# Attention of a two-layer encoder on one core: small sums by GpSimd, row sums ahead of a copy, first scores and exponents ahead of the last bank of a projection

## The chip, the cores and the metric

The kernel runs on one core of a Trainium2 chip. A core has five engines that run their own instruction streams and wait for each other by semaphores: TensorE (matmul, and beside it the loads of its weights), VectorE, ScalarE, GpSimd and SyncE, which here only issues DMAs. The metric is the time of one execution in microseconds (us), as the device measures it; the median of several executions is taken.

## The reference

Two layers work on a sequence of 1024 tokens (a grid of 16 rows and 64 columns) with 1024 features, in float32. One projection makes q, k, v (512 features each), z and x_c. The part that matters here is the attention of 8 heads of 64 features: every token looks at a window of 8 rows and 16 columns of its neighbours, with a bias for each offset, and its result is normed head by head before it goes, with two other mixers, through an output projection:

```
sc = einsum(q_row, k_band) * HEAD_DIM ** -0.5
p  = softmax(sc + bias)
o  = einsum(p, v_band)
mix = head_rms_norm(concat[o, gmlp, fourier], head_norm_g)   # y * rsqrt(mean(y*y) + EPS), per head
x  = x + mix @ w_out
x  = x + (silu(h @ w_gate) * (h @ w_up)) @ w_down            # h = rms_norm(x)
```

The kernel doesn't divide the exponents by their sum. With s for that sum and o for the sum of exponents times v, the normed head is o * rsqrt(mean(o*o) + EPS*s*s), which is the same.

## The kernel before

Float32 products are made from two halves: every operand is split into a high part (a rounded copy by ScalarE) and a low part (the rest, by VectorE or, for the weights of the attention half, by GpSimd: `piece_lo`, line 655), and a product is three matmuls: high by high, high by low, low by high (`split3`, lines 1789 to 1791).

The order of work on each engine is written out by hand, as one stream per engine; an instruction that waits holds up all that stands behind it on its engine. Within a layer the projections of x_c, z, v, q and k come first, in eight PSUM banks each. The k projection is the last. It goes through four feature tiles for all banks, and then finishes bank after bank, 0 to 7, with twelve matmuls each. VectorE scales a full bank (`k_raw`, line 1338), ScalarE makes the high part (`k_hi`, line 917), VectorE the rest (`k_lo`, `key_rest`, line 1333).

Then comes the attention loop. The tokens are cut into 8 tiles of 128 queries (8 rows by 16 columns), each with 384 keys. A tile has 8 heads, so there are 64 heads t; a step i of the loop takes heads 2i and 2i+1. For each pair TensorE makes scores (line 1937); VectorE adds the bias and takes the negative maximum (the logits, line 1362); ScalarE takes the exponent, in place, and sums it into the buffer `SUM`, which has room for two tiles (`probs`, line 932); TensorE turns the probabilities (line 1951); VectorE copies the even head and ScalarE the odd head out of PSUM (lines 1372 and 944); TensorE multiplies with v (values, line 1970). TensorE's stream runs in step i: scores i, values i-2, the turns of heads 2i-2 and 2i-1, and in the first eight steps the turn of a batch of the other two mixers (line 2010), which waits for the last scaled k bank.

The norm of a tile lies a tile later between these: VectorE copies the heads (line 1385), TensorE turns them to tokens (line 1985), ScalarE squares (line 956), VectorE sums rows of 64 (line 1400), and it makes EPS*s*s (line 1395) and the variance (line 1404); GpSimd raises the variance to the power -1/2 (line 682), VectorE scales (line 1409), TensorE turns back (line 1992), ScalarE copies the result out (line 961). ScalarE's exponent of the first head of a tile waits until the sums of the tile two before it, in the same half of `SUM`, have been squared (`o_eps`):

```
                    if t >= 16 and t % 8 == 0:
                        act.wait_ge(o_eps, l * 8 + t // 8 - 1)
```

GpSimd's stream in this stage holds one power for each tile and, after those of tiles 2, 4, 5 and 6, the low parts of weight pieces 18 to 22 of the output projection. ScalarE makes the high parts of these pieces at the ends of steps 14, 27, 30, 33 and 34 (line 743):

```
                    if t in (2, 4, 5, 6):
                        piece_lo(l, {2: 18, 4: 19, 5: 20, 6: 21}[t])
```

The sync queue loads the bias tables; the first load into the second bias buffer waits for the last rest of k, and further biases and rows of v stand behind it.

Of the kernel before, what the change touches and what calls it, by code (L numbers as in the profile page):

```python
# [27 lines left out]
P = 128  # L28
# [4 lines left out]
DH = 64  # L33
# [120 lines left out]
def build(nc, x, win, wout, wom, wg, wu, wd, bias, wsp, bsp, lng, lnb, gmix, ghead, gffn, gfin,  # L154
          tw, bd, ident, out):
    ctx = ExitStack()
    with ctx:
# [487 lines left out]
        def _(pool):  # L645
# [17 lines left out]
            for l in range(DEPTH):  # L663
                piece_lo(l, 2 if l else 3)
                pool.wait_ge(rt_var, l + 1)
                nc.gpsimd.tensor_tensor(RT[:, :], RT[:, :], NHALF[:, 0:8], ALU.pow).then_inc(rt_made, 1)
                for p in (3, 4, 5, 6, 7, 8)[not l:]:
                    piece_lo(l, p)
                pool.wait_ge(ln_var, l + 1)
                nc.gpsimd.tensor_tensor(LR[:, :], LR[:, :], NHALF[:, 0:8], ALU.pow).then_inc(ln_rstd, 1)  # L670
                for p in (14, 15, 9, 10, 12, 11):
                    piece_lo(l, p)
                for n in range(2):
                    pool.wait_ge(hs_var, l * 2 + n + 1)
# [30 lines left out]
        def _(act):  # L705
# [152 lines left out]
            for l in range(DEPTH):  # L858
# [55 lines left out]
                nc.scalar.activation(JUNK[:, :], EPS_T[:, :], ACT.Exp)  # L914
                for b in range(8):
                    act.wait_ge(k_raw, l * 8 + b + 1)
# [11 lines left out]
                def probs(t):  # L928
                    act.wait_ge(l_made, l * 64 + t + 1)
                    if t >= 16 and t % 8 == 0:  # L930
                        act.wait_ge(o_eps, l * 8 + t // 8 - 1)
                    nc.scalar.activation(L[:, t % 4, :], L[:, t % 4, :], ACT.Exp, scale=-1.0,
                                         bias=NM[:, t % 4:t % 4 + 1],
                                         accum_out=SUM[:, (t // 8) % 2, t % 8:t % 8 + 1]).then_inc(p_made, 1)

                for i in range(41):
                    if i < 32:
                        probs(2 * i)
# [6 lines left out]
                    if i < 32:  # L945
                        probs(2 * i + 1)
# [119 lines left out]
        def _(dve):  # L1066
# [152 lines left out]
            for l in range(DEPTH):  # L1219
# [115 lines left out]

                for b in range(8):
                    dve.wait_ge(acc_full, l * 40 + 32 + b + 1)
# [13 lines left out]
                for i in range(39):  # L1351
                    if i < 32:
                        for t in (2 * i, 2 * i + 1):
                            tile, h = divmod(t, 8)
                            dve.wait_ge(s_full, l * 64 + t + 1)
                            if t >= 4:
                                dve.wait_ge(pt_full, l * 64 + t - 3)
                            if h % 4 == 0:
                                dve.wait_ge(bias_landed[BIAS_BUF[tile]][h // 4], l * 48 + 16 * BIAS_NTH[tile])
                            dve.sem_inc(dve_passed, 1)  # L1360

                            nc.vector.tensor_tensor_reduce(
                                L[:, t % 4, :], B[t % 2][:, 0:NKEY], BIAS[BIAS_BUF[tile]][:, h, :], -1.0, 3e38,
                                ALU.add, ALU.min, NM[:, t % 4:t % 4 + 1]).then_inc(l_made, 1)
                    if i == 0:
                        key_rest(7)
                    if 1 <= i < 33:
# [19 lines left out]
                    if 7 <= i < 39 and i % 4 == 3:  # L1387
                        tile = (i - 7) // 4
                        s = SUM[:, tile % 2, :]
                        dve.wait_ge(p_made, l * 64 + 8 * tile + 8)  # L1390
                        if tile:
                            dve.wait_ge(o_norm, l * 8 + tile)
                        else:
                            dve.wait_ge(hs_norm, l * 2 + 2)
                        nc.vector.scalar_tensor_tensor(out=S2[:, :], in0=s, scalar=EPS, in1=s, op0=ALU.mult,
                                                       op1=ALU.mult).then_inc(o_eps, 1)
                    if i >= 8 and i % 4 == 0:
                        tile = (i - 8) // 4
                        dve.wait_ge(o_sq, l * 8 + tile + 1)
                        nc.vector.tensor_reduce(SS[:, 0:HA], B[4 + tile % 2][:, :].rearrange("p (h d) -> p h d", d=DH),  # L1400
                                                AX_X, ALU.add).then_inc(o_red, 1)
                        dve.wait_ge(o_eps, l * 8 + tile + 1)
                        dve.wait_ge(o_red, l * 8 + tile + 1)
                        nc.vector.scalar_tensor_tensor(out=SS[:, 0:HA], in0=SS[:, 0:HA], scalar=1.0 / DH,
                                                       in1=S2[:, :], op0=ALU.mult, op1=ALU.add).then_inc(o_var, 1)
                    if i >= 9 and i % 4 == 1:
                        tile = (i - 9) // 4
                        dve.wait_ge(o_rstd, l * 8 + tile + 1)
                        nc.vector.tensor_tensor(OT[:, :, :], B[6 + tile % 2][:, :].rearrange("p (h d) -> p h d", d=DH),
                                                SR[:, 0:HA].rearrange("p (h a) -> p h a", a=1)  # L1410
                                                .to_broadcast([P, HA, DH]), ALU.mult).then_inc(o_norm, 1)
# [347 lines left out]
        def _(pe):  # L1759
# [33 lines left out]
            for l in range(DEPTH):  # L1793
# [47 lines left out]
                def project(g, bank_free, order=BANKS):  # L1841
# [80 lines left out]
                project(4, lambda n, b: pe.wait_ge(q_raw, l * 8 + BANKS.index(b) + 1), range(8))  # L1922

                def scores(i):
# [9 lines left out]
                    for n, (qs, ks) in enumerate(((QH, KH_), (QH, KL), (QL, KH_))):  # L1934
                        for e in range(2):
# [5 lines left out]
                            if n == 2:  # L1941
                                mm.then_inc(s_full, 1)

# [94 lines left out]
                for i in range(33):  # L2038
                    if i < 32:
# [264 lines left out]
```

## Time and profile before

| | |
|---|---|
| median of 3 runs | 2086.79 us (2086.12 to 2088.03) |
| the profiled execution | 2087.66 us, its span 2085.9 us |
| busy: TensorE | 2062.2 us, 99% |
| busy: VectorE | 1447.4 us, 69% |
| busy: ScalarE | 834.5 us, 40% |
| busy: GpSimd | 222.1 us, 11% |
| attention stage of the first layer | from about 229.8 to 329 us of the span |

The span is the profiled stretch of that one execution. Engine names in the rows are PE (TensorE's matmuls), PEld (its weight loads), DVE (VectorE), ACT (ScalarE), POOL (GpSimd) and SP. A matmul's end is modelled, so TensorE's busy share hides short pauses; the starts of its weight loads show them. A row of the timeline gives the start and the length in us, the engine, the line, what is written from what, and in brackets the idle time of that engine just before it, with what ended it.

### The profile page before, as it was taken

How to read it: one execution, taken by the hardware profiler on the slowest of the kernel's cores; microseconds unless marked ns; L12 is line 12 of the kernel's file. 1: busy time of each engine (PE TensorE's matmuls, PEld its weight loads, DVE VectorE, ACT ScalarE, POOL GpSimd, SP SyncE). 2: the span in 40 equal slices, each digit the busy share in tenths (PEclk: the TensorE clock that was granted, in tenths of full speed). 3: DMA queues.
4: the chain of work that ended last, by engine and by line, in shares of the span. 5: the costliest groups of instructions: out<-in, count | busy, mean ns of one | idle time of the engine just before them, and what ended most of it. 6: DMA issues, size and time to landing. Idle time of an engine off the chain costs nothing.

```text
span 2085.9 us, 27897 instructions
## 1 busy us (share of the span) xinstructions
PE 2062.2 (99%) x10372; PEld 1703.3 (82%) x10372; DVE 1447.4 (69%) x2356; ACT 834.5 (40%) x1464; POOL 222.1 (11%) x103
## 2 busy tenths in 40 slices
PE   8999999999999999999999999999999999999998
PEld 7888778887888888888888887788878888888887
DVE  6414784788877777787843237747888777777877
ACT  5221573452333333444612217734433333334443
POOL 1322024300000000000023300332000000000000
PEclk9999999999999999999999999999999999999999
DMA  5122433314433236633221314441253333384333
GB/s 182 61 90 62 141 104 116 107 65 149 156 101 104 99 106 247 211 96 96 77 75 61 99 43 142 143 141 46 86 172 132 101 102 101 114 295 127 100 97 122
DMA packets 108694, 243.49 MB, mean 117 GB/s; under 512 B 11536, under 2 KB 16528, under 8 KB 108304
## 3 DMA queue, kind: packets, MB, share of 16 engines
q1 hardware_dynamic: 94688, 213.39, 31.7%
q10 hardware_dynamic: 13872, 28.31, 3.8%
q8 instruction: 84, 1.38, 0.3%
q14 instruction: 50, 0.41, 0.1%
HBM read 190.81 MB, written 50.86 MB: 116 GB/s over the span
## 4 chain that ended last, share of the span: by engine, by line
PE 92%; DVE 5%; issue 1%; ACT 1%; DMA 1%; ACTq 0%; POOL 0%; DVEq 0%
PE bank L1789 28%; PE bank L1791 27%; PE bank L1790 27%; PE bank L1970 2%; PE bank L1951 2%; PE bank L1937 2%; DVE s_lo L1181 1%; DVE t_lo L1451 0%; PE bank L1992 0%; PE bank L1885 0%; DMA w_g<-in_wg 0%; PE bank L1896 0%; PE bank L1895 0%; PE bank L1914 0%; PE bank L1985 0%
## 5 line engine op out<-in xcount | busy, mean ns | idle before, releaser
L1789 PE MATMUL bank<-t_hi,s_hi 128*128 128x512 f32 (+1 forms) x1336 | 517.6, 387 | 1.7 <-DVE hid_g L1564 0.7
L1790 PE MATMUL bank<-t_lo,s_hi 128*128 128x512 f32 (+1 forms) x1336 | 516.4, 387 | 0.0
L1791 PE MATMUL bank<-t_hi,s_lo 128*128 128x512 f32 (+1 forms) x1336 | 516.4, 387 | 0.0
L1789 PEld LDWEIGHTS bank<-t_hi,s_hi 128*128 128x128 f32 x1336 | 250.9, 188 | 55.4 <-DVE hid_g L1564 1.5
L1791 PEld LDWEIGHTS bank<-t_hi,s_lo 128*128 128x128 f32 x1336 | 250.9, 188 | 50.8
L1790 PEld LDWEIGHTS bank<-t_lo,s_hi 128*128 128x128 f32 x1336 | 250.9, 188 | 50.6
L655 POOL TENSOR_TENSOR w_lo<-w_raw,w_hi 128x1024 fp32r<-128x1024 f32 x65 | 161.2, 2490 | 962.0 <-ACT w_hi L743 820.2
L1789 PE MATMUL bank<-b_hi,s_hi 128*128 128x512 f32 x528 | 206.0, 390 | 0.1
L1791 PE MATMUL bank<-b_hi,s_lo 128*128 128x512 f32 x528 | 205.5, 389 | 0.0
L1790 PE MATMUL bank<-b_lo,s_hi 128*128 128x512 f32 x528 | 205.4, 389 | 0.0
L1789 PE MATMUL bank<-h_hi,w_hi 128*128 128x512 f32 x512 | 201.1, 393 | 0.0
L1791 PE MATMUL bank<-h_hi,w_lo 128*128 128x512 f32 x512 | 199.4, 389 | 0.0
L1790 PE MATMUL bank<-h_lo,w_hi 128*128 128x512 f32 x512 | 199.3, 389 | 0.0
L779 ACT ACTIVATE s_hi<-w_u 128x512 fp32r<-128x512 f32 x142 | 89.6, 631 | 222.7 <-PE bank L1791 174.4
L779 ACT ACTIVATE s_hi<-w_down 128x512 fp32r<-128x512 f32 x154 | 97.3, 632 | 197.1 <-PE bank L1791 194.9
L1181 DVE TENSOR_TENSOR s_lo<-w_down,s_hi 128x512 fp32r<-128x512 f32 x154 | 107.4, 698 | 73.0 <-ACT s_hi L779 72.9
L779 ACT ACTIVATE s_hi<-w_g 128x512 fp32r<-128x512 f32 x142 | 89.5, 630 | 162.5 <-PE bank L1791 102.0
L1789 PE MATMUL bank<-w_hi,h_hi 128*128 128x512 f32 (+1 forms) x384 | 137.6, 358 | 9.0 <-DVE h_lo L1076 8.8
L1790 PE MATMUL bank<-w_lo,h_hi 128*128 128x512 f32 (+1 forms) x384 | 136.7, 356 | 0.0
L1791 PE MATMUL bank<-w_hi,h_lo 128*128 128x512 f32 (+1 forms) x384 | 136.7, 356 | 0.0
L743 ACT ACTIVATE w_hi<-w_raw 128x1024 fp32r<-128x1024 f32 x67 | 70.1, 1057 | 128.9 <-DMA w_raw<-in_win 107.0
L1789 PEld LDWEIGHTS bank<-b_hi,s_hi 128*128 128x128 f32 x528 | 99.1, 188 | 21.1 <-issue 0.9
(222 smaller groups left out, 3242.2 us busy)
## 6 DMA issues: line engine op xcount, KB each, us to landing
w_g<-in_wg SPq DMA_DIRECT2D x44, 512.0 KB, 3.7
w_u<-in_wu SPq DMA_DIRECT2D x44, 512.0 KB, 4.4
t_raw<-hidden_t SPq DMA_DIRECT2D x88, 256.0 KB, 2.6
bias<-in_bias SPq DMA_DIRECT2D x24, 768.0 KB, 5.2
w_raw<-in_win SPq DMA_DIRECT2D x34, 512.0 KB, 4.0
t_raw<-hidden_b SPq DMA_DIRECT2D x66, 256.0 KB, 2.6
hidden_b<-hid_g SPq DMA_DIRECT2D x60, 256.0 KB, 2.0
hidden_t<-hid_x SPq DMA_DIRECT2D x44, 256.0 KB, 2.0
```

The lines of the kernel that those rows point to most:

```text
L655: nc.gpsimd.tensor_tensor(WL[s][:, :], WR[s][:, :], WH[s][:, :], ALU.subtract).then_inc(w_ready, 1)
L743: nc.scalar.activation(WH[s][:, :], WR[s][:, :], ACT.Copy).then_inc(w_hi, 1)
L779: nc.scalar.activation(SH[q % W_RING][:, :], weight_block(q), ACT.Copy).then_inc(s_hi, 1)
L1181: nc.vector.tensor_tensor(SL[q % W_RING][:, :], weight_block(q), SH[q % W_RING][:, :], ALU.subtract)\
L1789: nc.tensor.matmul(bank, lh, rh, start=start, stop=False)
L1790: nc.tensor.matmul(bank, lh, rl, start=False, stop=False)
L1791: return nc.tensor.matmul(bank, ll, rh, start=False, stop=stop)
L1937: mm = nc.tensor.matmul(B[e][:, 0:NKEY].rearrange("p (r c) -> p r c", c=KC), qs[hp, c, q0:q0 + P], grid(ks[hp, c, :])[:, 4 * rr:4 * rr + K ...
L1951: mm = nc.tensor.transpose(B[2 + t % 2][:, n * P:(n + 1) * P], L[:, t % 4, n * P:(n + 1) * P], IDENT[:, :])
L1970: mm = nc.tensor.matmul(B[4 + tile % 2][e * DH:(e + 1) * DH, c * P:(c + 1) * P], VB[j % 2][:, rr + n, h * DH:(h + 1) * DH], PT[:, h % 4, n ...
```

## The change

Four things are done. First, in the k projection the scores of step 0 are put between the sixth and the seventh matmul of the last bank's twelve; VectorE makes the two logits of step 0 ahead of the scaling of the last bank, and ScalarE the two exponents ahead of its high part. Second, the square of the sums and the variance go from VectorE to GpSimd, as two plain operations ahead of the power. Third, the factors are drawn elsewhere for this: the square of ScalarE takes the scale (64*EPS)**-0.5 and the last scaling takes EPS**-0.5, so that EPS and 1/64 fall out of the small operations. Fourth, VectorE's row sum of a tile goes ahead of the copy of the even head in its step; it now waits for the power of the tile before.

```
 # GpSimd
                 for t in range(8):
+                    pool.wait_ge(p_made, l * 64 + 8 * t + 8)
+                    if t:
+                        pool.wait_ge(o_var, l * 8 + t)
+                    nc.gpsimd.tensor_tensor(S2[:, :], SUM[:, t % 2, :], SUM[:, t % 2, :], ALU.mult).then_inc(o_eps, 1)
+                    pool.wait_ge(o_eps, l * 8 + t + 1)
+                    pool.wait_ge(o_red, l * 8 + t + 1)
+                    nc.gpsimd.tensor_tensor(SS[:, 0:HA], SS[:, 0:HA], S2[:, :], ALU.add).then_inc(o_var, 1)
                     pool.wait_ge(o_var, l * 8 + t + 1)
                     nc.gpsimd.tensor_tensor(SR[:, 0:HA], SS[:, 0:HA], NHALF[:, 0:HA], ALU.pow).then_inc(o_rstd, 1)
                     if t in (2, 4, 5, 6):
 # ScalarE
+                for b in range(8):
+                    if b == 7:
+                        probs(0)
+                        probs(1)
+                    act.wait_ge(k_raw, l * 8 + b + 1)
+                    nc.scalar.activation(KH_[...], KR_[...], ACT.Copy).then_inc(k_hi, 1)
...
-                    if i < 32:
+                    if 0 < i < 32:
                         probs(2 * i)
...
-                        nc.scalar.activation(B[4 + tile % 2][:, :], B[6 + tile % 2][:, :],
-                                             ACT.Square).then_inc(o_sq, 1)
+                        nc.scalar.activation(B[4 + tile % 2][:, :], B[6 + tile % 2][:, :], ACT.Square,
+                                             scale=(DH * EPS) ** -0.5).then_inc(o_sq, 1)
 # VectorE
                 for b in range(8):
+                    if b == 7:
+                        logits(0)
+                        logits(1)
                     dve.wait_ge(acc_full, l * 40 + 32 + b + 1)
...
                     if i == 0:
                         key_rest(7)
+                    if i >= 8 and i % 4 == 0:
+                        tile = (i - 8) // 4
+                        dve.wait_ge(o_sq, l * 8 + tile + 1)
+                        if tile:
+                            dve.wait_ge(o_rstd, l * 8 + tile)
+                        else:
+                            dve.wait_ge(hs_norm, l * 2 + 2)
+                        nc.vector.tensor_reduce(SS[:, 0:HA], B[4 + tile % 2][...], AX_X, ALU.add).then_inc(o_red, 1)
                     if 1 <= i < 33:
                         t = 2 * (i - 1)
...
-                        nc.vector.scalar_tensor_tensor(out=S2[:, :], in0=s, scalar=EPS, in1=s, op0=ALU.mult,
-                                                       op1=ALU.mult).then_inc(o_eps, 1)
...
-                        nc.vector.scalar_tensor_tensor(out=SS[:, 0:HA], in0=SS[:, 0:HA], scalar=1.0 / DH,
-                                                       in1=S2[:, :], op0=ALU.mult, op1=ALU.add).then_inc(o_var, 1)
...
-                        nc.vector.tensor_tensor(OT[:, :, :], B[6 + tile % 2][...], SR[...], ALU.mult).then_inc(o_norm, 1)
+                        nc.vector.scalar_tensor_tensor(out=OT[:, :, :], in0=B[6 + tile % 2][...],
+                            scalar=EPS ** -0.5, in1=SR[...], op0=ALU.mult, op1=ALU.mult).then_inc(o_norm, 1)
 # TensorE
                         for k in range(4, KT_D):
+                            if g == 4 and b == 7 and k == 6:
+                                scores(0)
                             mm = product(k, b)
...
-                    if i < 32:
+                    if 0 < i < 32:
                         scores(i)
```

## Rows read from the trace of the kernel before

**Rows 1.** The page, busy us, share of the span and instructions of TensorE and others.

```profile
PE 2062.2 (99%) x10372; PEld 1703.3 (82%) x10372; DVE 1447.4 (69%) x2356; ACT 834.5 (40%) x1464; POOL 222.1 (11%) x103
```

**Rows 2.** Waits of weight loads, 229 to 345 us: us, times, longest.

```profile
PEld bank L1937 <- DVE minus_max L1362: 3.6, 8, 0.9
```

**Rows 3.** Timeline at the end of the k projection.

```profile
229.83 0.19 PEld L1937 LDWEIGHTS bank<-k_hi,q_hi 64*128 64x128 f32 x2 [0.35 <-issue]
...
229.94 0.69 DVE L1338 SCALAR_TENSOR_TENSOR k_raw<-bank,rstd_mix 128x512 f32<-128x512 f32 x1 [0.64 <-PE bank L1791]
...
230.75 0.42 PEld L2010 LDWEIGHTS bank<-ident,xc_tok 128*128 128x128 f32 x4 [0.44 <-issue]
...
230.86 0.56 DVE L1362 CUSTOM_DVE_ANT_0 logits<-bank,bias 128x384 f32<-128x384 f32 x1 [0.22 <-PE bank L1937]
...
231.96 0.19 PEld L1937 LDWEIGHTS bank<-k_hi,q_hi 64*128 64x128 f32 x2 [0.79 <-DVE minus_max L1362]
```

**Rows 4.** Timelines of ScalarE, VectorE and weight loads, steps 8 to 11.

```profile
252.18 0.58 ACT L956 ACTIVATE bank<-bank 128x512 f32<-128x512 f32 x1
...
253.46 0.56 DVE L1372 COPY probs_t<-bank 128x384 f32<-128x384 f32 x1 [0.65 <-PE bank L1951]
...
254.60 0.68 DVE L1400 TENSOR_REDUCE head_ss<-bank 128x8 f32<-128x512 f32 x1
255.39 0.17 DVE L1404 SCALAR_TENSOR_TENSOR head_ss<-head_ss,exp_sum_sq 128x8 f32<-128x8 f32 x1
255.61 0.56 DVE L1362 CUSTOM_DVE_ANT_0 logits<-bank,bias 128x384 f32<-128x384 f32 x1
...
256.71 0.18 PEld L1937 LDWEIGHTS bank<-k_hi,q_hi 64*128 64x128 f32 x2 [0.84 <-DVE minus_max L1362]
...
259.49 0.18 PEld L1937 LDWEIGHTS bank<-k_hi,q_hi 64*128 64x128 f32 x2 [0.17 <-issue]
```

**Rows 5.** The same in step 18 and in steps 24 and 25.

```profile
277.39 0.18 PEld L1937 LDWEIGHTS bank<-k_hi,q_hi 64*128 64x128 f32 x2 [0.30 <-DVE minus_max L1362]
...
294.74 0.55 DVE L1362 CUSTOM_DVE_ANT_0 logits<-bank,bias 128x384 f32<-128x384 f32 x1
...
295.36 0.56 DVE L1372 COPY probs_t<-bank 128x384 f32<-128x384 f32 x1
...
296.31 0.65 PEld L1970 LDWEIGHTS bank<-probs_t,v_band 128*64 128x64 f32 x12 [0.25 <-issue]
```

**Rows 6.** Timelines of ScalarE, GpSimd, VectorE and weight loads, steps 28 to 30.

```profile
305.62 0.60 ACT L932 ACTIVATE logits<-logits,minus_max 128x384 f32<-128x384 f32 x1
...
305.80 2.37 POOL L655 TENSOR_TENSOR w_lo<-w_raw,w_hi 128x1024 fp32r<-128x1024 f32 x1 [7.29 <-ACT w_hi L743]
...
306.81 0.66 PEld L1970 LDWEIGHTS bank<-probs_t,v_band 128*64 128x64 f32 x12 [0.47 <-issue]
...
306.90 1.28 DVE L1404 SCALAR_TENSOR_TENSOR head_ss<-head_ss,exp_sum_sq 128x8 f32<-128x8 f32 x1
...
309.19 0.19 PEld L1937 LDWEIGHTS bank<-k_hi,q_hi 64*128 64x128 f32 x2 [0.91 <-DVE minus_max L1362]
```

**Rows 7.** Groups of GpSimd's instructions: busy us, mean ns, idle before.

```profile
L682 POOL TENSOR_TENSOR head_rstd<-head_ss,minus_half 128x8 f32<-128x8 f32 x16 | 26.2, 1638 | 196.5 <-DVE head_ss L1404 196.3
...
L700 POOL TENSOR_TENSOR rstd_tok_ffn<-rstd_tok_ffn,minus_half 128x2 f32<-128x2 f32 x2 | 1.4, 696 | 17.2 <-DVE rstd_tok_ffn L1127 17.2
...
L648 POOL MEMSET eps<- 128x1 f32 x1 | 0.1, 100 | 0.0
```

**Rows 8.** First matmul; stretches: us, PE busy (matmuls), others; third from last the clock.

```profile
8.82 0.55 PE L1789 MATMUL bank<-w_hi,h_hi 128*128 128x256 f32 x1 [8.82 <-DVE h_lo L1076]
...
9.00:13.00 4.00, 4.00 (x19) 1.00 1.04 399
14.00:18.00 4.00, 4.00 (x36) 1.00 0.55 220
...
2078.00:2079.00 1.00, 0.00 (x0) 0.00 (x0) 1.00 (x5) 0.00 (x0) 0.70 (x1) 0.84 0.80 267
```

More of the change, by code:

```diff
@@ L914, in _, with probs @@
                 nc.scalar.activation(JUNK[:, :], EPS_T[:, :], ACT.Exp)
+                def probs(t):
+                    act.wait_ge(l_made, l * 64 + t + 1)
+                    if t >= 16 and t % 8 == 0:
+                        act.wait_ge(o_eps, l * 8 + t // 8 - 1)
+                    nc.scalar.activation(L[:, t % 4, :], L[:, t % 4, :], ACT.Exp, scale=-1.0,
+                                         bias=NM[:, t % 4:t % 4 + 1],
+                                         accum_out=SUM[:, (t // 8) % 2, t % 8:t % 8 + 1]).then_inc(p_made, 1)
                 for b in range(8):
+                    if b == 7:
+                        probs(0)
+                        probs(1)
                     act.wait_ge(k_raw, l * 8 + b + 1)
@@ L926, in mixed_hi @@
                                              scale=GH[:, k:k + 1]).then_inc(mix_hi, 1)
[L928 to L934, printed above, removed]
                 for i in range(41):
-                    if i < 32:
+                    if 0 < i < 32:
                         probs(2 * i)
@@ L1334, in key_rest, with logits @@
                                             KH_[:, b // 2, half(b % 2)], ALU.subtract).then_inc(k_lo, 1)
+                def logits(t):
+                    tile, h = divmod(t, 8)
+                    dve.wait_ge(s_full, l * 64 + t + 1)
+                    if t >= 4:
+                        dve.wait_ge(pt_full, l * 64 + t - 3)
+                    if h % 4 == 0:
+                        dve.wait_ge(bias_landed[BIAS_BUF[tile]][h // 4], l * 48 + 16 * BIAS_NTH[tile])
+                    dve.sem_inc(dve_passed, 1)
+                    nc.vector.tensor_tensor_reduce(
+                        L[:, t % 4, :], B[t % 2][:, 0:NKEY], BIAS[BIAS_BUF[tile]][:, h, :], -1.0, 3e38,
+                        ALU.add, ALU.min, NM[:, t % 4:t % 4 + 1]).then_inc(l_made, 1)
                 for b in range(8):
+                    if b == 7:
+                        logits(0)
+                        logits(1)
                     dve.wait_ge(acc_full, l * 40 + 32 + b + 1)
@@ L1352, in _ @@
                     if i < 32:
[L1353 to L1364, printed above, removed]
+                        if i:
+                            logits(2 * i)
+                            logits(2 * i + 1)
                     if i == 0:
                         key_rest(7)
+                    if i >= 8 and i % 4 == 0:
[5 more added lines that the diff above has]
+                            dve.wait_ge(hs_norm, l * 2 + 2)
+                        nc.vector.tensor_reduce(SS[:, 0:HA], B[4 + tile % 2][:, :].rearrange("p (h d) -> p h d", d=DH),
+                                                AX_X, ALU.add).then_inc(o_red, 1)
                     if 1 <= i < 33:
@@ L1386, in _ @@
                             .then_inc(o_copied, 1)
[L1387 to L1394, printed above, removed]
-                        nc.vector.scalar_tensor_tensor(out=S2[:, :], in0=s, scalar=EPS, in1=s, op0=ALU.mult,
-                                                       op1=ALU.mult).then_inc(o_eps, 1)
[L1397 to L1403, printed above, removed]
-                        nc.vector.scalar_tensor_tensor(out=SS[:, 0:HA], in0=SS[:, 0:HA], scalar=1.0 / DH,
-                                                       in1=S2[:, :], op0=ALU.mult, op1=ALU.add).then_inc(o_var, 1)
                     if i >= 9 and i % 4 == 1:
@@ L1408, in _ @@
                         dve.wait_ge(o_rstd, l * 8 + tile + 1)
-                        nc.vector.tensor_tensor(OT[:, :, :], B[6 + tile % 2][:, :].rearrange("p (h d) -> p h d", d=DH),
-                                                SR[:, 0:HA].rearrange("p (h a) -> p h a", a=1)
-                                                .to_broadcast([P, HA, DH]), ALU.mult).then_inc(o_norm, 1)
+                        nc.vector.scalar_tensor_tensor(
+                            out=OT[:, :, :], in0=B[6 + tile % 2][:, :].rearrange("p (h d) -> p h d", d=DH),
+                            scalar=EPS ** -0.5, in1=SR[:, 0:HA].rearrange("p (h a) -> p h a", a=1)
+                            .to_broadcast([P, HA, DH]), op0=ALU.mult, op1=ALU.mult).then_inc(o_norm, 1)
                     if i == 37:
@@ L1921, in _ @@
                 project(3, lambda n, b: pe.wait_ge(mb_made if n < 4 else mc_made, l * 4 + n % 4 + 1))
-                project(4, lambda n, b: pe.wait_ge(q_raw, l * 8 + BANKS.index(b) + 1), range(8))
                 def scores(i):
@@ L1942, in scores @@
                                 mm.then_inc(s_full, 1)
+                project(4, lambda n, b: pe.wait_ge(q_raw, l * 8 + BANKS.index(b) + 1), range(8))
                 def turn_probs(t):
@@ L2038, in _ @@
                 for i in range(33):
-                    if i < 32:
+                    if 0 < i < 32:
                         scores(i)
```

## The prediction

> **What bounds the kernel now.** I read the page first: TensorE is busy for 99% of the span [rows 1], so only a stretch in which it waits can give anything back. Then the waits of TensorE's weight loads, cut to the attention stage of the first layer. There the reader is to see one row: the scores, which wait for VectorE's logits, 3.6 us in 8 waits [rows 2]. That is nearly all that this change can win in a layer, and 0.17 us of each wait is the pause that scores show when they wait for nothing (259.49) [rows 4]. Then the timeline of that stage, engine by engine. Away from those waits the attention loop runs at TensorE's own pace, and whatever makes another engine late there is paid in full. Both layers have this stage, so each term counts twice.
>
> A step is called i here, as in the loop; t is a head of a tile, 2i and 2i+1 in step i.
>
> **The first scores ahead of the last bank.** Before, the scores start at 229.83, VectorE scales the last k bank at 229.94, the first batch turn starts at 230.75, once that bank is scaled, and scores 1 at 231.96, once both logits are made [rows 3]. So TensorE has two gaps, 0.44 and 0.79 us long. After, six scores matmuls stand six products before the end of the projection. They cost there what they cost before, 0.48 us of loads (229.83 to the gap at 230.31) and the 0.25 that values wait behind scores [rows 5], and by the pause of 0.35 at the change from the projection some 0.2 us more. So the bank ends about 0.95 us later and is scaled at 230.9. The logits are then done: they start 1.03 us after the scores, as from 229.83 to 230.86, so at about 229.5 and 230.0, before the bank is full. But the turn waits for the scaled bank, 0.81 us behind the start of the scaling (229.94 to 230.75): 231.7. Nothing is left to lie in that gap, since the scores that filled it have gone ahead. The second gap closes, the first grows to 1.0 us. Scores 1 follow the turn by 0.42 and the pause of 0.17: 232.3 instead of 231.96. I take **+0.3** us; the bounds are −0.9 (both gaps go) and +0.5. The exponents ahead of the last high copy of k cost ScalarE nothing, since it waits there for the scaled bank. VectorE's last rest of k now waits for that copy, with the logits of step 1 queued behind it; they wait for scores 1 anyway. The sync queue's loads of the second bias wait for that rest: some 0.4 us later, with the loads of the third tile and of the next v rows behind them. VectorE showed no wait for a bias, so I cost it at nothing; uncovered it would be those 0.4 us.
>
> **Row sums ahead of the copy, two small operations off VectorE.** In step 8, the first with a row sum, VectorE stands idle for 0.65 us before the copy at 253.46, while ScalarE's squares are done at 252.76; the row sum follows at 254.60, the logits at 255.61, and scores 10 wait until 256.71, 0.84 us [rows 4]. After, the sum (0.68 us) fits into the idle time, the logits come 0.9 us earlier, and TensorE keeps its pace: **−0.67** (0.84 less the 0.17 of any switch). Scores 18 waited 0.30, of which **−0.13** goes [rows 5].
>
> In steps 12, 16, 20 and 24 no such idle time is there. In step 24 the second logits start at 294.74 and the copy at 295.36, and values 23 start at 296.31 at TensorE's pace, 0.95 us behind the copy's start [rows 5]. In the timeline VectorE starts an instruction 0.07 to 0.08 us ahead of the recorded end of the one before, if it waits for nothing. So after the change the sum starts 0.48 us behind the logits, at 295.22, and the copy 0.60 us behind the sum, at 295.82; with its 0.56 us it ends at 296.38, and the values follow some 0.05 us later: 296.43. That is +0.12 us in each of four steps, **+0.5**, between 0 and 0.8.
>
> The work saved in the other tiles (0.17 us for a sum of variance [rows 4]) lies beside TensorE's pace and gives nothing more. The scaling of the tokens with two multiplications instead of one keeps its shape; a scalar_tensor_tensor of that size takes 0.69 us [rows 3], and GpSimd's answer is there earlier. The scale in ScalarE's square is free.
>
> **GpSimd's queue, the step that decides.** Square, sum and power of a tile now stand in GpSimd's queue, behind the weight piece that the tile before it issues. In step 28 the exponent for t = 56 overwrites the sums of tile 5 and so waits for the square of tile 5; this wait was there before, and VectorE had made that square in step 27. Now it is GpSimd's, behind the subtraction of piece 19. That one can't start before ScalarE's high part of the piece, the instruction just ahead of t = 56: it runs from 305.80 for 2.37 us, while t = 56 started at 305.62 [rows 6]. So the order is fixed: high part, GpSimd's 2.37 us, square, exponent. No row shows a small product on GpSimd. A power of 8 columns takes 1.64 us and one of 2 columns 0.70, so about 0.16 us a column and 0.38 us without any; a memset of one column takes 0.10 [rows 7]. I bound the square by 0.10 and 0.40 and take 0.25, nearer to neither. Then t = 56 starts at about 308.5, 2.9 us late. Queued behind it on ScalarE are the copy for t = 55, which values 27 wait for, the exponent of t = 57 and all of step 29. From t = 56 to values 27 it was 1.19 us (305.62 to 306.81), so values 27 start at 309.7. TensorE was ready at 306.59 (its gap of 0.47 is 0.22 over the usual 0.25), so it stands for 3.1 us.
>
> What that replaces: values 27 had waited 0.22 us, and scores 30 waited until 309.19 [rows 6], because VectorE's sum of variance took 1.28 us, to the end of GpSimd's piece. That stall goes. Without its wait of 0.74 (0.91 less 0.17) scores 30 follow values 27 by 1.64 us, so they start at 311.3: **+2.1** us, between 1.9 and 2.3 if the wait binds, −0.96 if it does not. TensorE stays behind by this to the end of the layer; the wait of values 30, which ScalarE makes with piece 20, stays as it was.
>
> [...]
>
> **The end of the layer.** For tile 7 GpSimd's sum takes the place of VectorE's on a chain that TensorE waits for. It costs 0.10 to 0.40 us [rows 7] and saves the 0.17 of rows 4: **+0.1**, between −0.1 and +0.3.
>
> Sum of a layer: 0.3 − 0.67 − 0.13 + 0.5 + 2.1 + 0.1 = 2.2 us; two layers 4.4.
>
> **The clock.** A gap of 3.1 us is longer than any other inside the kernel: the longest now in the attention is 0.9. At the end, in a microsecond without a matmul behind a few small ones, the granted clock has a mean of 0.84: it falls to the low level of 1.2 GHz within it. At the start, after 8.82 us of idle, matmuls come at the low pace, 19 in the 4 us from 9, and 36 in those from 14, though the clock column reads 1.00 there [rows 8]. So the low level, once there, lasted 4.2 to 5.2 us of work and cost 1 − 19/36 = 0.47 of it, about 2.3 us. If the gap in step 28 lets the clock fall, 0 to 2.3 us follow in each layer, less what the wait of values 30 then covers. I take **+1.0** a layer, 2.0 in all. The Trainium skill, TensorE: Matmul & The Clock Gate, Part 1, has the array return to the low level after idle and leave it after sustained work; by it the sum is 6.4 us where the gap counts as idle and 4.4 where it does not.
>
> **The rivals.** (A, forecast) The stall comes and the clock falls: 2087.66 + 6.4 = 2094.1 us for the profiled execution. Its span is 2085.9, and it lay 0.87 above the median of 2086.79; in terms of the median 2093.2, from 2091.5 to 2095.5. (B) The stall comes and the clock holds, as it did through gaps of 0.9 us: +4.4, 2091.2. Against it speaks the fall at the end; for it, that dense work stands on both sides of this gap. (C) The other side: the wait at t = 56 does not bind, because the square of tile 5 finds GpSimd free. Then step 28 gives 0.96 a layer instead of taking 2.1: 0.3 − 0.67 − 0.13 + 0.5 − 0.96 + 0.1 = −0.9, two layers −1.8, 2085.0. It decides from the point where piece 19 ends before t = 56 is due; rows 6 speak against it, since the piece starts later than the exponent did. (D) The start pays as written, −0.9 instead of +0.3, with the stall and no fall of the clock: 4.4 − 2.4 = +2.0, 2088.8; the turn's wait for the scaled bank speaks against it.
>
> **How the numbers follow.** A 0.5, B 0.32, C 0.12, D 0.06. A measurement of this kernel can tell about 0.2%, 4.2 us: faster is below 2082.6, slower above 2091.0. A is slower but for 0.03; B lies on the bound, half and half; C is within, with 0.04 faster, where the start pays or the copies cost nothing as well; D is half within and half faster, where its stall is short. That makes slower 0.63, within 0.30, faster 0.07. The predicted time is A's, 2093.2. The range takes in B and D and A's upper end with the clock's bound: 2088 to 2096.5; it leaves out C and a clock that stays low longer.
>
> **What would show it.** In the profile of the changed kernel, step 28 of both layers: GpSimd's small product right behind the subtraction of piece 19, ScalarE idle for almost 3 us before it, and weight loads of the values with a gap of about 3 us. A granted clock below 1.00 within the 5 us behind it tells A from B. At the start, one gap of 1.0 us before the first batch turn and none before scores 1; at scores 10 no wait; values 11, 15, 19 and 23 each 0.1 us late behind VectorE's copy. The prediction is wrong if t = 56 starts with no wait, or if the attention stage grows by less than 1 us a layer.

## The result and the profile after

The changed kernel takes 2094.32 us (median of 7 executions, 2093.98 to 2095.19), the kernel before, measured again beside it, 2087.59. The ratio is 1.0034, 95% interval 1.0024 to 1.0043: slower by 6.7 us. The prediction had 2093.2 us, and 2094.1 for the profiled execution. That one took 2094.2, with a span of 2092.3 us, 6.4 longer.

The page's first part, in answer to [rows 1]: VectorE has 11 us less to do, GpSimd 6 us more in 32 more instructions, and TensorE is busy for 99% as before.

```profile
PE 2064.4 (99%) x10372; PEld 1704.4 (81%) x10372; DVE 1436.6 (69%) x2324; ACT 836.1 (40%) x1464; POOL 228.3 (11%) x135
```

Step 28 of the first layer, in answer to [rows 6]; timelines of ScalarE, GpSimd and the weight loads. Here the scores are L1947, the values L1982, the exponent L927, the weight pieces L750 and L655, the small square L684.

```profile
304.05 1.04 ACT L750 ACTIVATE w_hi<-w_raw 128x1024 fp32r<-128x1024 f32 x1
...
305.17 2.36 POOL L655 TENSOR_TENSOR w_lo<-w_raw,w_hi 128x1024 fp32r<-128x1024 f32 x1 [7.93 <-ACT w_hi L750]
307.49 0.20 POOL L684 TENSOR_TENSOR exp_sum_sq<-exp_sum 128x8 f32<-128x8 f32 x1
...
307.78 0.61 ACT L927 ACTIVATE logits<-logits,minus_max 128x384 f32<-128x384 f32 x1 [2.69 <-POOL exp_sum_sq L684]
...
308.39 0.47 ACT L955 ACTIVATE probs_t<-bank 128x384 f32<-128x384 f32 x1
...
308.98 0.66 PEld L1982 LDWEIGHTS bank<-probs_t,v_band 128*64 128x64 f32 x12 [3.28 <-issue]
...
311.28 0.29 PEld L1947 LDWEIGHTS bank<-k_hi,q_hi 64*128 64x128 f32 x2 [0.33 <-issue]
...
314.87 0.19 PEld L1947 LDWEIGHTS bank<-k_hi,q_hi 64*128 64x128 f32 x2 [0.17 <-issue]
```

This is read from the bottom of a chain of four: TensorE stands for 3.28 us ahead of values 27 (308.98), because the copy of head 55 that they need (308.39) stands on ScalarE behind exponent t = 56, and ScalarE stood for 2.69 us ahead of that exponent, whose releaser is named: GpSimd's small square. That took 0.20 us, but it started only at 307.49, behind 2.36 us of piece 19. The gap's own row says "issue", not the releaser; the chain is seen on the other engines.

What the gap did to the clock, in stretches; the columns are the length, the busy time and instructions of PE, PEld, DVE, ACT and POOL, the granted clock (1.00 is 2.4 GHz), the DMA share and GB/s:

```profile
306.00:309.00 3.00, 0.02 (x2) 0.03 (x1) 1.05 (x5) 1.22 (x4) 2.84 (x4) 1.00 0.00 0
309.00:310.00 1.00, 0.99 (x13) 0.83 (x14) 0.00 (x0) 1.00 (x4) 0.68 (x1) 0.88 0.00 0
310.00:313.00 3.00, 3.00 (x16) 2.23 (x17) 1.33 (x3) 1.62 (x5) 0.00 (x0) 0.50 0.03 5
313.00:314.00 1.00, 1.00 (x15) 0.83 (x12) 0.87 (x4) 0.57 (x2) 0.00 (x0) 0.92 0.00 0
```

The granted clock is still 1.00 in the idle microseconds; it falls to 0.50 (1.2 GHz) after work has come back, stays there for over 3 us, and returns.

The other places, in answer to [rows 3 to 5]: the start (k_raw is L1366, the first batch turn L2022), scores 10, values 23, values 30, and the last turn of tokens (L2004).

```profile
226.71 0.69 DVE L1366 SCALAR_TENSOR_TENSOR k_raw<-bank,rstd_mix 128x512 f32<-128x512 f32 x1 [0.64 <-PE bank L1801]
...
230.39 0.69 DVE L1366 SCALAR_TENSOR_TENSOR k_raw<-bank,rstd_mix 128x512 f32<-128x512 f32 x1 [0.36 <-PE bank L1801]
...
231.19 0.42 PEld L2022 LDWEIGHTS bank<-ident,xc_tok 128*128 128x128 f32 x4 [1.28 <-issue]
231.78 0.19 PEld L1947 LDWEIGHTS bank<-k_hi,q_hi 64*128 64x128 f32 x2 [0.17 <-issue]
...
255.83 0.19 PEld L1947 LDWEIGHTS bank<-k_hi,q_hi 64*128 64x128 f32 x2 [0.17 <-issue]
...
295.70 0.64 PEld L1982 LDWEIGHTS bank<-probs_t,v_band 128*64 128x64 f32 x12 [0.36 <-DVE probs_t L1400]
...
318.10 0.66 PEld L1982 LDWEIGHTS bank<-probs_t,v_band 128*64 128x64 f32 x12 [0.60 <-DVE probs_t L1400]
...
332.12 0.42 PEld L2004 LDWEIGHTS bank<-ident,att_tok 128*128 128x128 f32 x4 [0.49 <-DVE att_tok L1418]
```

At the start one gap of 1.28 us (1.0 in the prediction) stands where there were 0.44 and 0.79; scores 10 no longer wait; values 23 wait 0.11 more for VectorE's copy; values 30 wait 0.60 as before. The row of values 30 names VectorE's copy, but that had ended at 317.57; ScalarE's copy of the odd head, held up by its high part of piece 20, ended at 317.98, just ahead of them.

### The profile page after: what moved, and what is told of

Its sections match the earlier page's. It is cut to its first block, busy times and chain, and to the rows that moved or that the text cites. A ratio compares the mean times of both kernels' runs of the same rounds, so it can differ in the third digit from the quotient of the medians.

```text
span 2092.3 us, 27911 instructions
## 1 busy us (share of the span) xinstructions
PE 2064.4 (99%) x10372; PEld 1704.4 (81%) x10372; DVE 1436.6 (69%) x2324; ACT 836.1 (40%) x1464; POOL 228.3 (11%) x135
## 4 chain that ended last, share of the span: by engine, by line
PE 91%; DVE 5%; issue 2%; ACT 1%; DMA 1%; POOL 0%; ACTq 0%; DVEq 0%; POOLq 0%
PE bank L1799 27%; PE bank L1801 27%; PE bank L1800 27%; PE bank L1982 2%; PE bank L1963 2%; PE bank L1947 2%; DVE s_lo L1192 1%; DVE t_lo L1461 0%; PE bank L1897 0%; PE bank L2004 0%; PE bank L2022 0%; PE bank L1908 0%; PE bank L1907 0%; PE bank L1926 0%; POOL head_rstd L689 0%
## 5 line engine op out<-in xcount | busy, mean ns | idle before, releaser
L655 POOL TENSOR_TENSOR w_lo<-w_raw,w_hi 128x1024 fp32r<-128x1024 f32 x65 | 161.4, 2495 | 969.3 <-ACT w_hi L750 827.7
L750 ACT ACTIVATE w_hi<-w_raw 128x1024 fp32r<-128x1024 f32 x67 | 70.3, 1058 | 128.2 <-DMA w_raw<-in_win 106.6
```

Of the source, the lines that this page charges most:

```text
L655: nc.gpsimd.tensor_tensor(WL[s][:, :], WR[s][:, :], WH[s][:, :], ALU.subtract).then_inc(w_ready, 1)
L750: nc.scalar.activation(WH[s][:, :], WR[s][:, :], ACT.Copy).then_inc(w_hi, 1)
```

## The experiments

In the table "stage" is the time from the start of the scaling of k bank 6 to the start of the last `turn_tokens` (TensorE's turn back of the scaled tokens, line 1992 before, called the turn of tokens here) in the profiled execution, in the first and the second layer; it leaves out whatever moves the rest of a run.

| kernel | median us | before beside it | ratio, 95% | stage, us |
|---|---|---|---|---|
| before | | | | 101.93, 101.81 |
| changed | 2094.32 | 2087.59 | 1.0034 (1.0024 to 1.0043) | 105.41, 105.46 |
| e1_square_first | 2088.05 | 2087.59 | 1.0002 (0.9993 to 1.0011) | 101.90, 102.07 |
| e2_fill_gap | 2093.55 | 2087.59 | 1.0030 (1.0019 to 1.0042) | 103.92, 104.06 |
| e3_start_alone | 2087.61 | 2087.59 | 1.0002 (0.9993 to 1.0011) | 102.24, 102.08 |
| e5_gpsimd_alone | 2093.30 | 2087.59 | 1.0028 (1.0017 to 1.0039) | 103.71, 105.25 |
| e4_sums_alone | 2086.34 | 2087.49 | 0.9994 (0.9985 to 1.0003) | 101.49, 101.48 |
| f1_queue_mended | 2086.56 | 2087.49 | 0.9995 (0.9986 to 1.0003) | 101.09, 101.23 |
| f2_no_start | 2084.66 | 2087.49 | 0.9987 (0.9979 to 0.9996) | 100.40, 100.40 |
| f3_early_turn | 2083.65 | 2087.49 | 0.9982 (0.9974 to 0.9991) | 100.02, 99.94 |
| g1_rest_later | 2083.79 | 2087.17 | 0.9983 (0.9974 to 0.9991) | 99.97, 99.95 |
| g2_fill_16 | 2092.46 | 2087.17 | 1.0024 (1.0014 to 1.0034) | 103.90, 104.04 |
| g3_piece_alone | 2086.08 | 2087.17 | 0.9995 (0.9986 to 1.0004) | 101.08, 101.20 |

**The squares ahead of the weight pieces (e1).** In the changed kernel, GpSimd's stream; nothing else:

```
+                    if t in (0, 1, 2, 4):
+                        square(t)
...
                     if t in (2, 4, 5, 6):
+                        square(t + 1)
                         piece_lo(l, {2: 18, 4: 19, 5: 20, 6: 21}[t])
```

> The changed kernel with one thing undone in GpSimd's queue: the square of the next tile's sums is issued ahead of the weight pieces that follow a tile's power, instead of behind them. My theory is that the order in this queue makes the loss: the exponent for t = 56 then starts without a wait, the granted clock stays at 1.00, and VectorE's old stall at the variance stays away as well. By the changed kernel's trace that takes 3.0 us of gap and 1.5 us of low clock out of each layer: 2094.3 - 9.0 = 2085.3 us, about 2 us below the kernel before. Rival one, the small operations on GpSimd are slow wherever they stand: 2092 or more. Rival two, the first scores and the copies that stand behind the row sums cost it: less than 3 us come back, 2091 or more.

The stall and the low clock went, as the first theory has it; the stage is 3.4 to 3.5 us shorter than the changed kernel's. But it is no shorter than that of the kernel before (101.90 and 102.07 against 101.93 and 101.81), and the time is 2.8 us above what I expected. Its timelines of GpSimd and the weight loads (sum of variance L691, power L693, turn of tokens L2009) say why:

```profile
305.65 2.38 POOL L655 TENSOR_TENSOR w_lo<-w_raw,w_hi 128x1024 fp32r<-128x1024 f32 x1 [7.76 <-ACT w_hi L755]
307.97 0.21 POOL L691 TENSOR_TENSOR head_ss<-head_ss,exp_sum_sq 128x8 f32<-128x8 f32 x1
308.26 1.64 POOL L693 TENSOR_TENSOR head_rstd<-head_ss,minus_half 128x8 f32<-128x8 f32 x1
...
306.66 0.66 PEld L1987 LDWEIGHTS bank<-probs_t,v_band 128*64 128x64 f32 x12 [0.49 <-DVE probs_t L1405]
...
308.30 0.19 PEld L1952 LDWEIGHTS bank<-k_hi,q_hi 64*128 64x128 f32 x2 [0.17 <-issue]
...
310.68 0.42 PEld L2009 LDWEIGHTS bank<-ident,att_tok 128*128 128x128 f32 x4 [1.01 <-DVE att_tok L1423]
```

Scores 30 no longer wait (0.17 for 0.91), but the power of tile 5 still stands behind piece 19, and a step later TensorE waits 1.01 us for what is scaled with it: the 0.74 gained is 0.84 lost. I had costed this wait at nothing.

**The gap filled (e2), to price the clock.** The changed kernel, with transposes of a constant while TensorE stands:

```
+                    if i == 29:
+                        pe.wait_ge(pt_dve, l * 32 + 28)
+                        for _ in range(24):
+                            nc.tensor.transpose(B[2][:, 3 * P:4 * P], IDENT[:, :], IDENT[:, :])
```

> The changed kernel with 24 turns of a constant tile added in step 29, ahead of values 27, into a part of a bank that nothing reads; they lie in the gap of 3.0 us, at 0.11 us each 2.6 us. The gap in the useful work stays. If the fall of the clock costs the 1.5 us a layer that I read behind the gap, the clock stays at 1.00 and the time falls by 2.5 to 3 us, to about 2091.5. If what follows the gap is slow for another reason (engines that catch up with each other), the time stays at 2094.3; if the turns don't fit the gap it rises.

The weight loads of this kernel, then VectorE's wait for a feed-forward weight:

```profile
306.94 2.60 PEld L2056 LDWEIGHTS bank<-ident 128*128 128x128 f32 x24 [0.37 <-DVE probs_t L1400]
309.88 0.66 PEld L1982 LDWEIGHTS bank<-probs_t,v_band 128*64 128x64 f32 x12 [0.33 <-issue]
...
311.52 0.19 PEld L1947 LDWEIGHTS bank<-k_hi,q_hi 64*128 64x128 f32 x2 [0.17 <-issue]
...
314.29 0.19 PEld L1947 LDWEIGHTS bank<-k_hi,q_hi 64*128 64x128 f32 x2 [0.17 <-issue]
```

```profile
481.95 0.69 DVE L1168 TENSOR_TENSOR w_g<-w_g 128x512 f32<-128x512 f32 x1 [3.64 <-DMA w_g<-in_wg]
```

From scores 30 to scores 31 it is 2.77 us, where the changed kernel took 3.59, and the stage is 1.49 and 1.40 us shorter: that is the clock's price in a layer. Values 27 still come as late as before, so the rest of the stall is waiting, not clock. The median fell by 0.8 us only, not by the 2.5 to 3 expected. In this execution, at 2094.99 us the longest of the seven, a weight of the first feed-forward came late (a wait of 3.64 us, against 2.42 in the changed kernel), and one of the second too (1.63 against 0.22); from the end of a stage on, each layer is 1.3 to 1.4 us longer than in the changed kernel. That took most of the gain back here; what it did in the other executions, and so to the median, isn't shown.

**A shorter filling (g2)**, 16 transposes for 24, asks whether the late transfer belongs to the filling.

> The whole change with 16 transposes of a constant in step 29 ahead of values 27 (24 in the kernel before this one of the series), still some of the stall filled, nothing taken away. With 24, TensorE's clock held and the stage was 1.4 us shorter in each layer, but one weight transfer of each feed-forward landed later in that profile and the time fell by 0.8 us alone. My theory: the late transfers were that execution's, the clock holds, scores 30 to scores 31 takes 2.8 us, the transfer for w_g near 480 us waits 2.4 us on VectorE as in the changed kernel (not 3.6), and the time is 2091.5. Rival (something of the filled kernel itself puts the transfer late): 3.6 us again and 2093.5; or the clock falls with the shorter filling: 3.6 us from scores 30 to 31.

Timelines of the weight loads and of VectorE, and a stretch of the clock:

```profile
307.26 1.73 PEld L2056 LDWEIGHTS bank<-ident 128*128 128x128 f32 x16 [0.36 <-DVE probs_t L1400]
310.19 0.66 PEld L1982 LDWEIGHTS bank<-probs_t,v_band 128*64 128x64 f32 x12 [1.20 <-issue]
```

```profile
481.13 0.69 DVE L1168 TENSOR_TENSOR w_g<-w_g 128x512 f32<-128x512 f32 x1 [2.46 <-DMA w_g<-in_wg]
```

```profile
310.00:313.00 3.00, 2.78 (x32) 2.21 (x34) 1.30 (x3) 2.81 (x9) 0.89 (x1) 1.00 0.00 0
```

The transfer came in time (2.46), so the filling as such doesn't make it late. The median is still 1 us above the 2091.5 expected. The clock held through a gap of 1.20 us, and the stage is as long as with 24. Against the kernel before beside each, the excess fell from 6.7 to 5.3 us, half of the 2.9 that the stages give. In the two profiled executions the other half lies ahead of the stage: the one with 16 scaled bank 6 of the first layer 1.25 us later (227.96 against 226.71), before it reaches any difference. The intervals of the two ratios overlap, so whether that holds for the medians stays open.

**The start alone (e3).** The kernel before with the first part of the change.

> The kernel before with only the first scores, logits and exponents ahead of the last bank of the k projection. My theory: the turn of the first batch waits for the scaled bank with nothing in front of it, and scores 1 come 0.33 us later in each layer: 2087.6 + 0.7 = 2088.3 us. The rival, that both gaps at the start close: 0.9 us less in each layer, 2085.8.

Its weight loads:

```profile
230.60 0.42 PEld L2023 LDWEIGHTS bank<-ident,xc_tok 128*128 128x128 f32 x4 [1.27 <-issue]
231.18 0.19 PEld L1948 LDWEIGHTS bank<-k_hi,q_hi 64*128 64x128 f32 x2 [0.17 <-issue]
```

The gap moved to the first batch turn and grew to 1.27 us; the stage is 0.31 and 0.27 us longer, nothing that the times can tell (1.0002). The start by itself doesn't pay.

**The small sums alone (e5).** The kernel before with GpSimd's part and its factors, the row sum behind the copy, the start as it was.

> The kernel before with only the square and the variance on GpSimd (and the factors drawn into the square and the scaling); the row sum stays behind the copy, the first scores stay behind the projection. My theory: this part alone makes the loss. In each layer +2.1 us of stall and +1.5 of clock, -0.4 at scores 10 (VectorE loses its variance there), -0.1 at scores 18, +0.1 at the end: +3.1, so 2087.6 + 6.2 = 2093.8 us, with a gap of 3 us ahead of values 27. The rival, that the sums ahead of the copy or the first scores make it: no more than 2088.

So nearly the whole loss is in this part. Its profile holds both cases of the clock, after gaps of 3.28 us in both layers; stretches of the first layer, then of the second:

```profile
309.00:311.00 2.00, 1.76 (x20) 1.45 (x22) 0.37 (x1) 1.81 (x7) 0.91 (x1) 1.00 0.03 8
311.00:314.00 3.00, 3.00 (x32) 2.41 (x34) 2.42 (x8) 2.01 (x6) 0.00 (x0) 1.00 0.01 3
```

```profile
1341.00:1344.00 3.00, 3.00 (x24) 2.46 (x24) 1.16 (x2) 2.25 (x7) 0.64 (x1) 0.65 0.00 0
1344.00:1346.00 2.00, 2.00 (x19) 1.42 (x16) 1.04 (x4) 1.05 (x4) 0.00 (x0) 0.67 0.05 8
```

In the first it held, in the second it fell. The stages grew by 1.78 and 3.44 us; the difference of 1.66 is the price of the clock once more, within one execution.

**The row sums alone (e4).** The kernel before with the row sum ahead of the copies; square and variance stay on VectorE.

> The kernel before with one edit: VectorE's row sum of the squared heads stands ahead of the copies of the transposed probabilities; square and variance stay on VectorE, the start as before. My theory: -0.67 a layer at scores 10, +0.10 at each of four steps where the copy now stands behind the row sum (values 11, 15, 19 and 23), nothing at scores 18 and in steps 28 to 30, where VectorE's variance still ends with a weight piece: -0.3 a layer, 2087.0 us, and no gap of 3 us anywhere. Rival (the row sum ahead of the copy makes the gap before values 27, not GpSimd's queue): a gap of some 3 us there and a time above 2090.

```profile
256.21 0.19 PEld L1943 LDWEIGHTS bank<-k_hi,q_hi 64*128 64x128 f32 x2 [0.17 <-issue]
...
308.93 0.19 PEld L1943 LDWEIGHTS bank<-k_hi,q_hi 64*128 64x128 f32 x2 [0.92 <-DVE minus_max L1362]
```

Scores 10 wait for nothing, scores 30 still 0.92 us as in [rows 6], and there is no gap of 3 us. The stage is 0.44 and 0.33 us shorter, close to the 0.3 expected; the time can't tell it from no change (0.9985 to 1.0003).

**The queue mended (f1).** As e1, and piece 19 behind tile 5's power; the pieces' part, against the changed kernel:

```
-                    if t in (2, 4, 5, 6):
-                        piece_lo(l, {2: 18, 4: 19, 5: 20, 6: 21}[t])
-                    if t == 6:
-                        piece_lo(l, 22)
+                    if t in (2, 5, 6):
+                        square(t + 1)
+                        piece_lo(l, {2: 18, 5: 19, 6: 21}[t])
+                    if t in (5, 6):
+                        piece_lo(l, {5: 20, 6: 22}[t])
```

> The whole change, and in GpSimd's queue the squares of the next tile's exponent sums stand ahead of a weight piece (as when only the squares went ahead) and the low part of piece 19 behind the variance and power of tile 5 instead of behind those of tile 4. My theory (what was left there of the 6.7 us is the wait of turn_tokens(5) for a power that stood behind piece 19: 1.01 us against the usual 0.25 or so, 0.8 a layer): both waits in steps 28 to 30 are at the usual 0.2 to 0.4 us, scores 30 to scores 31 takes 2.8 us instead of 3.6, time 2086.4 us (0.8 a layer under 2088.05). Rival (the copies delayed by the row sum and the later start cost more than I charged, and the wait of turn_tokens(5) was covered): 2088.0 with a new wait in its place.

Timelines of GpSimd and the weight loads:

```profile
306.34 0.20 POOL L691 TENSOR_TENSOR head_ss<-head_ss,exp_sum_sq 128x8 f32<-128x8 f32 x1 [8.28 <-DVE head_ss L1398]
306.62 1.64 POOL L693 TENSOR_TENSOR head_rstd<-head_ss,minus_half 128x8 f32<-128x8 f32 x1
...
308.38 2.38 POOL L655 TENSOR_TENSOR w_lo<-w_raw,w_hi 128x1024 fp32r<-128x1024 f32 x1
...
310.01 0.42 PEld L2009 LDWEIGHTS bank<-ident,att_tok 128*128 128x128 f32 x4 [0.17 <-issue]
```

Sum and power first, the piece behind them, and the turn of tokens waits for nothing: 0.8 us a layer off the stage of e1, as expected.

**The piece alone (g3).** The same move of piece 19 in the changed kernel, the squares where they were.

> The whole change with one edit in GpSimd's queue: the low part of piece 19 stands behind the power of tile 5 instead of that of tile 4; the squares stay where the change puts them. My theory (it is this one piece, waiting for ScalarE's step 27, that shuts in the square of tile 5, and with it everything from exponent 56 on): the gap of 3 us before values 27 and the fall of the clock vanish, as with the squares ahead and the piece moved; 2086.5 us, 7.8 under the changed kernel. Rival (the squares behind pieces 18 and 20 to 22 stall the exponents too): a gap at another step and a time above 2088.

Timelines of the weight loads (values 27) and of GpSimd:

```profile
306.09 0.66 PEld L1982 LDWEIGHTS bank<-probs_t,v_band 128*64 128x64 f32 x12 [0.48 <-DVE probs_t L1400]
...
307.47 2.37 POOL L655 TENSOR_TENSOR w_lo<-w_raw,w_hi 128x1024 fp32r<-128x1024 f32 x1
```

2086.08 us, the gap of 3.28 us back at 0.48, and stages as with f1 (101.08, 101.20): moving one piece one place in GpSimd's queue undoes the whole loss of the change.

**Without the start (f2).** The mended queue, the start of the kernel before, and the row sum ahead of the copy in step 8 alone.

> GpSimd's part of the change with the mended queue order (squares of the next tile first, piece 19 behind tile 5's power), the start as before the change, and the row sum ahead of the copy in step 8 alone (behind it in steps 12, 16 and so on). My theory, by terms per layer against the kernel before: scores 10 -0.67, scores 18 -0.13, copies 0, and VectorE's variance no longer held to the end of a weight piece in steps 28 to 30, -0.9: -1.7 a layer, 2084.2 us. Rival (the 0.9 of steps 28 to 30 was covered by something else): 2086.0.

**The start mended (f3).** In the kernel of f2 the change's start again, with two edits:

```
-                    pe.wait_ge(k_raw, l * 8 + 8)
+                    pe.wait_ge(k_raw, l * 8 + (8 if i else 7))
...
-                    if i == 0:
+                    if i == 1:
                         key_rest(7)
```

> As the kernel without the start part, but with the start of the change and two edits in it: the first batch turn, which writes bank 6, waits for the seventh scaled bank of the k projection instead of the eighth, and VectorE makes the low part of the eighth behind the logits of step 1 instead of step 0. My theory (what took the start's gain is that TensorE stood 1.28 us in front of the first batch turn, for VectorE's eighth bank, with scores 1 queued behind it): the 1.28 us falls to some 0.3, scores 1 comes 0.7 us earlier behind the projection than in the kernel before instead of 0.33 later, and the time is 2082.8 us (2084.2 less 0.7 a layer). Rival (scores 1 then waits for the logits of step 0 or for exponents by as much): 2084.2 to 2084.9.

f2 is faster than the kernel before, by 2.8 us (its stages by 1.53 and 1.41, where 1.7 was expected). f3 is faster still, by 3.8, the best of all with g1; my 2082.8 was too low. Its weight loads:

```profile
230.96 0.19 PEld L1961 LDWEIGHTS bank<-k_hi,q_hi 64*128 64x128 f32 x2 [0.17 <-issue]
...
234.12 0.64 PEld L1996 LDWEIGHTS bank<-probs_t,v_band 128*64 128x64 f32 x12 [0.59 <-DVE probs_t L1405]
```

Scores 1 come 0.75 us earlier behind bank 6 than in f2 (3.98 for 4.73), but values 0 then wait 0.59 us for a copy that stands behind the late low part: 0.4 of the 0.7 is left.

**The low part behind that copy (g1).** `key_rest(7)` one instruction later.

> As the kernel with the early first batch turn, but VectorE makes the low part of the eighth k bank behind the copy of step 1 instead of ahead of it. My theory (in that kernel the start gained 0.75 us a layer at scores 1 and gave 0.34 back at values 0, which waited 0.59 us for a copy that stood behind this low part): the wait before values 0 falls to 0.25, 0.34 a layer, time 2083.0 us against 2083.65. Rival (values 0 waits for ScalarE's copy or the next scores wait instead): 2083.6.

A miss, and the rival's case: values 0 still wait 0.47 us, for ScalarE's copy, and scores 3 wait 0.06 more than usual behind them. Timelines of VectorE, ScalarE and the weight loads:

```profile
232.43 0.55 DVE L1403 COPY probs_t<-bank 128x384 f32<-128x384 f32 x1
...
232.98 0.47 ACT L960 ACTIVATE probs_t<-bank 128x384 f32<-128x384 f32 x1
...
233.52 0.66 PEld L1996 LDWEIGHTS bank<-probs_t,v_band 128*64 128x64 f32 x12 [0.47 <-DVE probs_t L1403]
...
235.66 0.19 PEld L1961 LDWEIGHTS bank<-k_hi,q_hi 64*128 64x128 f32 x2 [0.23 <-DVE minus_max L1362]
```

The row of values 0 names VectorE's copy, but that ended at 232.98; ScalarE's copy of the odd head ended at 233.45, just ahead of them.

## Why the prediction was right

Case A came. Its terms beside the first layer's trace, us, with three rows of the kernel before that they rest on (the scaling of bank 6, scores 31 and the last turn of tokens):

```profile
227.22 0.69 DVE L1338 SCALAR_TENSOR_TENSOR k_raw<-bank,rstd_mix 128x512 f32<-128x512 f32 x1 [0.64 <-PE bank L1791]
...
311.98 0.18 PEld L1937 LDWEIGHTS bank<-k_hi,q_hi 64*128 64x128 f32 x2 [0.17 <-issue]
...
329.15 0.42 PEld L1992 LDWEIGHTS bank<-ident,att_tok 128*128 128x128 f32 x4 [0.42 <-DVE att_tok L1409]
```


| term | predicted | measured | how |
|---|---|---|---|
| start | +0.3 | +0.33 | scaling of bank 6 to scores 1: 5.07, before 4.74 |
| scores 10 | −0.67 | −0.70 | scores 1 to 10: 24.05, before 24.75 |
| scores 18 | −0.13 | −0.13 | 0.17 for 0.30 |
| copies, four steps | +0.5 | +0.40 | values 11, 15, 19, 23 each 0.36 for 0.25 or so |
| GpSimd's queue | +2.1 | +2.07 | 3.28 less 0.25, less the old 0.22 and 0.74 |
| clock | +1.0 | +1.46 | values 27 to scores 30 2.30 for 1.64, 30 to 31 3.59 for 2.79 |
| layer's end | +0.1 | +0.07 | 0.49 for 0.42 |
| sum | 3.2 | 3.50 | the stage: +3.48 |

In the second layer the stage grew by 3.65: there scores 18 had no wait to lose (0.17 before), and values 11 waited 0.49.

**The step that decides** was right in mechanism and size. The order high part, 2.36 us of GpSimd, square, exponent is in the trace as written, and g3 shows it by experiment: with the piece moved, nothing else changed, stall and clock fall vanish. The square takes 0.20 us; I took 0.25.

**The clock** is the one term that I mis-sized. I subtracted what the wait of values 30 would cover; it covered nothing, that wait is 0.60 us with and without. The clock cost 1.46 us in the first layer where I took 1.0; e2 gives 1.4 to 1.5 us a layer, e5 1.66. That case B had a real chance also shows: in e5 the clock held in one of two layers behind the same gap. The profile of the changed kernel shows a fall in both layers; the mean clock of a whole execution, 0.997 or 0.998 in its seven and 0.998 or 0.999 before, is too coarse to say in how many layers it fell each time.

**The stall that went** (scores 30, 0.74) went with the sum of variance off VectorE: e4 keeps it there and keeps the stall. Whether it would also go with piece 19 moved and the sum left on VectorE was not run. VectorE's 1.28 us for 8 columns ends with GpSimd's subtraction [rows 6], and 0.17 is what it takes alone [rows 4]. By the Trainium skill, SBUF — State Buffer, section "Who interferes with whom", a VectorE instruction with two inputs in SBUF contends with a GpSimd instruction that reads SBUF, through a port pair that is an exclusive lock; the rows agree in time: VectorE's sum ends at 308.18, GpSimd's subtraction at 308.17. On GpSimd the sum queues behind the piece instead: e1 shows that this costs TensorE as much, until the piece is moved too (f1).

**The total** for the profiled execution, 2094.1 us against 2094.2, is nearer than its terms, and that is luck: the two stages grew by 7.1 us together, not by 6.4, and this execution scaled bank 6 of the first layer at 226.71, 0.5 us earlier than the one of the kernel before (227.22), ahead of all that the change touches.

**The median** came out 1.1 us above the forecast. Some 0.8 of it is the 0.87 that I took off the profiled execution for a median of three; with seven executions the median of the kernel before is 2087.59, so that offset was mostly chance.

## What to carry to other kernels

Before small work goes to an idle engine, look at what stands ahead of it in that engine's queue and what that waits for: GpSimd was 11% busy, and still a product of 0.2 us cost 2 us, because a long piece released by the waiting engine itself stood before it. Then order the queue by who waits: moving one weight piece behind the small chain took the loss of 6.7 us away, and with the squares ahead of the pieces too, the row sum moved only where VectorE had idle time, and one wait cut to the bank it needs, a gain of 3.8 came out. A stall of 3.28 us on TensorE cost half as much again by its clock here, in three of four layers.

## What the runs showed of the hardware

- The clock falls late: 1.00 through an idle stretch of 3 us, 0.50 only 0.8 to 1.4 us after work had come back, for over 3 us. Behind the same gap of 3.28 us it fell in both layers of one profile and in one of two of another (e5); behind gaps of 1.20 (g2) and 1.28 us no fall was seen. What decides it was not settled.
- In these traces GpSimd takes 0.20 us for a product or sum of 128 x 8 in float32, and 1.64 for a power of that shape.
- Seven profiled executions with the changed start reached scores 1 of the first layer between 231.18 and 233.01 us, before any of their differences is reached; the spans carry that spread, and the stages don't.
